# ScalarE issues the two stores of each expert block itself, and GpSimd leaves the expert rounds

**Trace summary.** The page is one execution under the profiler, slowest core; times in us unless marked ns, Lnnn a source line. Parts: engine busy times, 40 slices in busy tenths (PEclk is TensorE's granted clock), DMA queues, the critical chain, the costliest instruction groups (busy, mean ns, idle before and its releaser), DMA issues. The chain is left out here.

```text
span 2272.4 us, 29748 instructions
## 1 busy us (share of the span) xinstructions
PE 2119.6 (93%) x10294; PEld 1221.9 (54%) x10295; DVE 888.0 (39%) x1822; ACT 697.2 (31%) x1188; POOL 109.6 (5%) x195
## 2 busy tenths in 40 slices
PE   6999999999899999999679999999997999999993
PEld 4777677788633333333267776777885333333331
DVE  4685575435511111111348755834454111111112
ACT  3346644232211111111234476431322111111110
POOL 3000000000000000000200000000000000000002
PEclk9999999999899999999879999999998999999997
DMA  9622122225489999999912222221353999999994
GB/s 283 264 75 75 38 75 75 74 87 197 173 337 425 423 421 425 422 421 425 330 63 75 75 75 73 75 76 69 117 197 131 415 424 423 422 424 422 421 424 185
DMA packets 121661, 547.28 MB, mean 241 GB/s; under 512 B 16288, under 2 KB 18528, under 8 KB 105040
## 3 DMA queue, kind: packets, MB, share of 16 engines
q1 hardware_dynamic: 107168, 497.06, 54.5%
q0 software_dynamic: 14176, 49.09, 5.9%
q10 hardware_dynamic: 240, 0.09, 0.0%
HBM read 511.87 MB, written 36.44 MB: 241 GB/s over the span
## 5 line engine op out<-in xcount | busy, mean ns | idle before, releaser
L783 PE MATMUL bank<-hT_r,ring_r 128*128 128x512 f32 x1632 | 534.7, 401 | 13.4 <-DVE ring_r L1176 7.7
L783 PEld LDWEIGHTS bank<-hT_r,ring_r 128*128 128x128 f32 x1632 | 310.1, 190 | 95.0 <-issue 29.4
L783 PE MATMUL bank<-X_r,ring_r 128*128 128x512 f32 x816 | 321.1, 393 | 0.0
L1176 DVE TENSOR_TENSOR ring_r<-ring,ring_r 128x1024 fp32r<-128x1024 f32 x166 | 201.6, 1222 | 136.7 <-ACT ring_r L935 133.3
L1406 DVE TENSOR_TENSOR hT<-hT,bank 128x256 f32<-128x256 f32 x64 | 27.0, 421 | 569.6 <-ACT hT L1077 569.6
L828 PE MATMUL bank<-hn,PT 128*64 128x512 f32 x1056 | 242.8, 602 | 4.4 <-DVE PT L1370 4.4
L860 PE MATMUL bank<-ring,hT 128*64 128x512 f32 x1024 | 225.3, 592 | 1.9 <-DVE hT L1380 1.9
L860 PE MATMUL bank<-mix,hT 128*64 128x512 f32 x1024 | 225.2, 592 | 0.0
L935 ACT ACTIVATE ring_r<-ring 128x1024 fp32r<-128x1024 f32 x166 | 172.8, 1052 | 56.1 <-PE bank L783 35.4
L783 PEld LDWEIGHTS bank<-X_r,ring_r 128*128 128x128 f32 x816 | 155.3, 190 | 34.1 <-issue 3.6
L828 PEld LDWEIGHTS bank<-hn,PT 128*64 128x64 f32 x1056 | 77.3, 139 | 157.6 <-issue 155.2
(11 more groups left out here) (190 smaller groups left out, 2346.1 us busy)
## 6 DMA issues: line engine op xcount, KB each, us to landing
mix<-in_w_up SPq DMA_DIRECT2D x32, 2048.0 KB, 18.1
mix<-in_w_gate SPq DMA_DIRECT2D x32, 2048.0 KB, 13.7
ring<-in_w_up SPq DMA_DIRECT2D x32, 2048.0 KB, 17.9
ring<-in_w_gate SPq DMA_DIRECT2D x32, 2048.0 KB, 12.8
ring<-in_w_down SPq DMA_DIRECT2D x32, 2048.0 KB, 15.2
mix<-in_w_down SPq DMA_DIRECT2D x32, 2048.0 KB, 16.0
ring<-in_w_in SPq DMA_DIRECT2D x28, 2048.0 KB, 7.9
results_by_slot<-hT POOLq DMA_DIRECT2D x128, 128.0 KB, 6.3
```

The lines of the kernel that those rows point to most:

```text
L783: ins = pe.matmul(ps[:, :], stationary, moving, start=first and j == 0, stop=last and j == 2)
L1176: dv.tensor_tensor(w_r, w, hi.bitcast(F32), ALU.subtract).then_inc(lo_done, 1)
```

**Old kernel.**

| what | before |
|---|---|
| time, median of 3 runs | 2276.31 us (2275.39 to 2276.6) |
| profiled execution: time / span | 2274.03 us / 2272.4 us |
| busy share of the span: TensorE, VectorE, ScalarE, GpSimd | 93%, 39%, 31%, 5% |
| 900 to 1000 us (expert rounds): busy TensorE / ScalarE / GpSimd | 98.02 / 19.25 / 7.38 us |
| the same stretch: granted clock of TensorE, DMA rate | 1.00, 423 GB/s |
| start of two successive rounds' last copy by ScalarE | 947.30 us, 962.54 us |
| a store of a half block by GpSimd, 128 KB: issue, median issue to landing | 528 ns, 6.3 us |
| ScalarE's three transfer issues at the start of the kernel | 0.42, 0.44, 0.45 us |
| TensorE from 28 to 40 / 40 to 60 / 60 to 80 / 80 to 100 us: busy | 12.00 / 16.44 / 19.44 / 19.75 us |

**Computes.**

```python
def mixer_layer(x, norm_g, w_in, q_gain, k_gain, sinks, w_br_a, w_br_b, w_out, bias):
    h = rms_norm(x, norm_g)
    proj = h @ w_in                      # (512, 1024) @ (1024, 7424)
    aq, ak, av, rq, rk, rv, rg, gate_a, gate_b = jnp.split(proj, IN_SPLITS, axis=-1)
    ya = sliding_attention(aq, ak, av, q_gain, k_gain, sinks, bias) @ w_br_a
    yb = retention(rq, rk, rv, rg) @ w_br_b      # rotary on rq and rk
    merged = jax.nn.sigmoid(gate_a) * ya + jax.nn.sigmoid(gate_b) * yb
    return x + merged @ w_out

def hier_moe(x, norm_g, w_rg, w_re, w_gate, w_up, w_down):
    h = rms_norm(x, norm_g).reshape(t, d)
    # top group of 4, top 2 of its 8 experts, weights buf_w; rows sorted by expert
    xb = h[buf_tok].reshape(nb, MOE_BLOCK, d)
    def expert_block(args):
        xblk, e = args
        return (jax.nn.silu(xblk @ w_gate[e]) * (xblk @ w_up[e])) @ w_down[e]
    yb = lax.map(expert_block, (xb, block_e)).reshape(buf, d)
    y = jax.ops.segment_sum(yb * buf_w[:, None], buf_tok, num_segments=t)
    return x + y

for l in range(2):
    x = mixer_layer(x, ...)
    x = hier_moe(x, ...)
```

**Change tried.** ScalarE waits for its own copy and issues the two stores of the block. GpSimd no longer waits and stores in each round; it adds up the number of blocks and waits for the last copy and the last store before it gathers. The first count of 16 on `y_out` no longer comes from the first zero transfer but from ScalarE, which then waits for `zeroed` before its loop over the layers.

```diff
--- before.py
+++ after.py
@@ -544,12 +544,10 @@
             zero = rot[:, :, :].rearrange("p a t -> p (a t)")
             for i in range(MAXBLK * BLK // P):
 
-                pl.dma_start(ybuf[i * P:(i + 1) * P, :], zero).then_inc(y_out if i == 0 else zero_out, 16)
+                pl.dma_start(ybuf[i * P:(i + 1) * P, :], zero).then_inc(zero_out, 16)
             cnt = pl.alloc_register("pl_blocks")
             pl.reg_mov(cnt, 0)
-            glob = pl.alloc_register("pl_row")
-            pl.wait_ge(zero_out, 16 * (MAXBLK * BLK // P - 1))
-            pl.wait_ge(y_out, 16)
+            pl.wait_ge(zero_out, 16 * (MAXBLK * BLK // P))
             pl.sem_inc(zeroed, 1)
             for l in range(DEPTH):
                 def W(s, per, c):
@@ -563,18 +561,12 @@
                 pl.dma_start(gains[:, 1, :], ffn_norm[bass.ds(l, 1), :].to_broadcast([P, D])).then_inc(gain2_in, 16)
                 W(routed, 1, 1)
                 pl.sem_inc(passed_pl, 1)
-                pl.reg_mov(glob, 0)
                 with pl.Fori(0, NE) as e:
                     nb = pl.value_load(nblk[0:1, bass.ds(e, 1)], min_val=1, max_val=8)
-                    with pl.Fori(0, nb):
-                        c = pl.snap(cnt)
-                        g = pl.snap(glob)
-                        pl.wait_ge(y_done, c + 1)
-                        for h in range(2):
-                            pl.dma_start(ybuf[bass.ds(g * BLK, BLK), 512 * h:512 * (h + 1)],
-                                         yrow[BLK * h:BLK * (h + 1), :]).then_inc(y_out, 16)
-                        pl.reg_add(cnt, cnt, 1)
-                        pl.reg_add(glob, glob, 1)
+                    pl.reg_add(cnt, cnt, nb)
+                c = pl.snap(cnt)
+                pl.wait_ge(y_done, c)
+                pl.sem_inc(passed_pl, 1)
                 c = pl.snap(cnt)
                 pl.wait_ge(y_out, c * 32 + 16)
                 pl.sem_inc(passed_pl, 1)
@@ -893,6 +885,9 @@
             prep = ac.alloc_register("ac_prepared")
             ac.reg_mov(cnt, 0)
             ac.reg_mov(prep, 0)
+            glob = ac.alloc_register("ac_row")
+            ac.sem_inc(y_out, 16)
+            ac.wait_ge(zeroed, 1)
             for l in range(DEPTH):
                 def W(s, per, c):
                     ac.wait_ge(s, l * per + c)
@@ -1069,6 +1064,7 @@
                     ac.reg_add(prep, prep, 1)
 
                 take_rows()
+                ac.reg_mov(glob, 0)
                 with ac.Fori(0, NE) as e:
                     nb = ac.value_load(nblk[0:1, bass.ds(e, 1)], min_val=1, max_val=8)
                     with ac.Fori(0, nb):
@@ -1078,7 +1074,13 @@
                         take_rows()
                         ac.wait_ge(y_full, c + 2)
                         ac.wait_ge(y_out, c * 32 + 16)
+                        g = ac.snap(glob)
                         ac.activation(yrow, bank[4][:, :], ACT.Copy).then_inc(y_done, 1)
+                        ac.wait_ge(y_done, c + 1)
+                        for h in range(2):
+                            ac.dma_start(ybuf[bass.ds(g * BLK, BLK), 512 * h:512 * (h + 1)],
+                                         yrow[BLK * h:BLK * (h + 1), :]).then_inc(y_out, 16)
+                        ac.reg_add(glob, glob, 1)
                         ac.reg_add(cnt, cnt, 1)
 
 
```

**After the run.** The edit cost 2.8% of the run time.

| what | before | changed |
|---|---|---|
| time, median (lowest to highest) | 2275.85 us (2275.34 to 2276.6, 4 runs) | 2339.16 us (2338.48 to 2341.37, 4 runs) |
| ratio to before, 95% interval | | 1.028 (1.0262 to 1.0297) |
| profiled execution: time / span | 2274.03 / 2272.4 us | 2341.37 / 2339.6 us |
| busy TensorE / GpSimd | 2119.6 / 109.6 us | 2121.2 / 43.7 us |
| first squares of ScalarE | 9.06 us | 77.70 us |

The profiled pair lies 67 us apart and the medians 63 us: the profiled execution of before was 1.8 us under its median, that of the changed kernel 2.2 us over it. TensorE's busy time hardly moved, so the loss is idle time. Every execution told of here ran at a mean granted clock of 0.97 to 0.98, except one of the ten with the late wait (first experiment), which took 3001.29 us at 0.69 and is in no ratio; without it the median of that kernel is 2272.14 and not 2272.55 us.

The account below looks back on a forecast made before the run. The prediction took TensorE to set the pace of the expert rounds, and ScalarE's early wait for the zeros to delay everything at the start. Sum: 2276.3 + 75 - 1.2 - 2 = 2348 us, range 2341 to 2354.

Parts of the forecast that it names:

- The main cause: Before ScalarE's layer loop: its new wait for `zeroed` delays first squares and TensorE's projection work, +75 us.
- when the zeros end: At the start: zeros in at about 83.5 us, as one 2 MB weight load (about 5 us) no longer competes.
- The waits that vanish: At the start: ScalarE's 1.24 us wait for the first weights goes, as they will long be there; -1.2 us.
- The rounds keep their length: Expert rounds: TensorE sets the pace at 15.24 us; ScalarE's two issues, about 0.9 us, hide before a wait over 4 us.
- The rival in which traffic of DMA bounds the rounds: 64 rounds: GpSimd's slower queue cost them; about 20 us gained, leaving about 2328 us; chances faster 0.01, same 0.01.
- The other rival: Expert rounds: stores in a hardware queue lengthen each, 0.1 us each giving 6 us; no chance of its own given.
- The gain of the stores: Last store of each layer: issuing straight behind ScalarE's copy saves about 1 us, twice; -2 us.

Follow-up runs that it names:

- first experiment: The changed kernel with ScalarE's wait for the zeros moved from before its layer loop to just before its first expert round: 2272.55 us, ratio 0.999 (0.998 to 1.0).

**Why the prediction was right in its cause and 9 us too high in its size.**

**The main cause was named and holds.** The prediction said that ScalarE's new wait for the zeros, which stands before its loop over the layers, holds up the first squares and all of TensorE's projections, and that nothing wins the time back. The trace has ScalarE idle for 67.49 us in front of the first squares, which come at 77.70 us and not at 9.06. With the wait moved to just before the first expert round, and all else of the change kept, the kernel took 2272.55 us against 2274.91 us before; with the wait alone added to the kernel before, it took 2343.37 us. With 8 transfers of zeros in place of 24 the changed kernel took 2318.05 us, so the wait is as long as the zeros' bytes make it. The kernel became slower by 63.3 us, 2275.85 to 2339.16, because of where one wait stands.

**The step that failed: when the zeros end.** The prediction let the zeros land at about 83.5 us and ScalarE start at about 84, 75 us late. It took the end of all DMA traffic in the kernel before, 88 us, for the end of the zeros, and subtracted one load of weights of 2 MB, 5 us. But from 83 us on that traffic was another load of weights, issued at 79.7 us: from 83 to 89 us SyncE's queue moved 1.92 MB and GpSimd's 0.03 MB. The last zeros had landed at 84.8 us before (issued at 45.8, landed 39.0 us later), and in the changed kernel they landed at 77.6 us, 7.2 us sooner. Of this, 5.0 us is the load issued at 47.7 us (2.10 MB at 419 GB/s), which is held back when ScalarE stands still, since TensorE then frees no slot; 0.8 us is that GpSimd issued the zeros at 32.97 and not at 33.73 us; 0.8 us that 0.34 MB less of the first weights was left to move after 28 us; about 0.6 us is left, and the second load, which had moved 0.16 MB by 83 us, can be 0.4 us of it. So the one load was priced rightly, and the date from which it was subtracted was some 3.5 us too late. ScalarE started at 77.70, a delay of 68.64 and not 75 us: 6.4 of the 8.5 us by which the forecast of the loss (71.8 us) lies over the measured one. With two more loads of 2 MB, both moving beside the zeros, the squares came at 87.79 us and the kernel took 2348.95 us, 9.8 us more than the changed kernel. By the Trainium skill, page "DMA: Bandwidth & Descriptors", section "Issuing engines are not separate DMA queues", transfers of all issuing engines run on the same 16 DMA engines and interleave; the trace agrees, with 10.1 us for these 4.19 MB that SyncE issues between GpSimd's.

**The waits that vanish: right.** The prediction took off 1.2 us, ScalarE's wait for the first weights. At ScalarE's split of these weights the shift is 67.30 us (24.87 to 92.17), so 1.34 us went there. By the first copy of a projection it is 66.52 us (35.95 to 102.47): 0.8 us more, which came from fewer slow matmuls, told in the last section. That part belongs to this execution: with the wait alone the same stretch had more slow matmuls than the kernel before.

**The rounds keep their length: right.** TensorE sets the pace, and the 32 rounds of the first layer are 15.24 us each in both kernels. The rival in which traffic of DMA bounds the rounds and GpSimd's queue costs them time is ruled out by this: they did not become shorter without GpSimd's stores. ScalarE's two issues took 1.24 us, not 0.9, and were hidden: 2.13 us of waiting for TensorE is left behind them, where 4.3 us were before. The other rival, rounds lengthened by the stores in a hardware queue, would have shown in the kernel whose wait stands behind the first mixer and whose ScalarE stores, and that one is not slower than before (2272.55 against 2274.91 us). The same section of that page of the Trainium skill says that issuing from other engines saves only the issuing engine's time; the trace agrees for the rounds, as the stores' median landing went from 6.3 to 7.6 us and no round of the first layer felt it.

**The gain of the stores: about right in size, by luck.** The prediction took off 2 us, 1 us at each layer's end, for a gather that starts sooner. With the wait behind the first mixer the kernel was 2.4 us faster than before (ratio 0.998 to 1.0, at the edge of the noise), but copy to gather shrank by only 0.62 us (5.12 to 4.50) in the second layer, and in the first layer nothing of it was left: the first gather instruction itself took 1.91 us in place of 1.01, and VectorE's first sum began 12.47 us after the copy (1183.42 to 1195.89), where it was 11.77 us (1114.92 to 1126.69). The rest is at the very end of the program, 2.5 us, told in the last section. The prediction did not have it.

**Where the time lies in the traces.** Along the two profiled executions, whose spans differ by 67.2 us, the shift is +68.6 us at the first squares, -2.1 to the first copy of a projection, +2.0 to the first round of the first layer, 0.0 in that layer's rounds, +2.1 to the last copy of the second layer, -0.9 from there to the last store of results (0.6 of it at the first gather), and -2.5 from that store to the end. The medians differ by 63.3 us, so some 4 us of the 67.2 belong to these two executions and not to the change. The two middle terms can be such: the changed kernel's execution has a stretch from 330.5 to about 333.9 us at the lower level of TensorE's granted clock (0.50), where the matmuls are 0.43 and not 0.23 us apart, and the 1.1 us in its last five rounds. No run shows what brings them about.

**What to carry to other kernels.**

When an engine takes over a job that another engine had prepared, the wait for that preparation moves into the new engine's stream and holds up everything behind it there: put it directly before its first use, here some 600 us later, where it is free. To date the end of a background transfer in the changed kernel, list every transfer that shared the DMA engines with it and ask of each whether its own trigger still comes in time; one that no longer does gives back the bytes that it moved before that transfer ended, at the full rate. And take the end of the transfer from its own landings or its own queue: the end of all traffic can be that of a load that came behind it, here 88.1 against 84.8 us.

**What the runs showed that was not expected.**

**The end of the program depends on what GpSimd has issued.** The span ends well after the last store of results, whose bytes have landed some 3 us after it is issued. From that issue to the end of the span it is 10.8 us in the kernel before and in the one with the wait alone (GpSimd stores), 8.3 us in the changed kernel and in those with the late wait and with two more loads (ScalarE stores), and 7.0 us with 8 transfers of zeros. The last store in four of them (before, changed, wait alone, eight zeros), and the software queue's packets in the same order, from their pages:

```profile
2261.62 0.53 POOL L590 DMA_DIRECT2D out_x<-X  x1 [2.22 <-DVE X L1104]
```

```profile
2331.29 0.53 POOL L582 DMA_DIRECT2D out_x<-X  x1 [2.22 <-DVE X L1106]
```

```profile
2331.01 0.53 POOL L590 DMA_DIRECT2D out_x<-X  x1 [2.22 <-DVE X L1105]
```

```profile
2310.20 0.53 POOL L582 DMA_DIRECT2D out_x<-X  x1 [3.06 <-DVE X L1106]
```

```profile
q0 software_dynamic: 14176, 49.09, 5.9%
```

```profile
q0 software_dynamic: 8032, 32.30, 3.8%
```

```profile
q0 software_dynamic: 14176, 49.09, 5.7%
```

```profile
q0 software_dynamic: 5728, 23.92, 3.0%
```

The spans end at 2272.4, 2339.6, 2341.8 and 2317.2 us. So 6144 packets fewer go with 2.5 us, and 2304 fewer again with 1.3 us. Six kernels agree in this; what the time is spent on is not shown by the profile, and no run tests it, so that the packets are the cause stays open.

**The first matmuls of a projection start slow, for a stretch that varies.** Timeline of TensorE, kernel before:

```profile
27.93 0.77 PE L783 MATMUL bank<-hT_r,ring_r 128*128 128x512 f32 x1 [4.08 <-DVE X_r L1198]
28.50 0.63 PE L783 MATMUL bank<-X_r,ring_r 128*128 128x512 f32 x1
28.92 1.06 PE L783 MATMUL bank<-hT_r,ring_r 128*128 128x512 f32 x2
...
32.76 0.63 PE L783 MATMUL bank<-hT_r,ring_r 128*128 128x512 f32 x2
33.23 0.39 PE L783 MATMUL bank<-X_r,ring_r 128*128 128x512 f32 x1
```

of the changed kernel:

```profile
95.22 0.77 PE L775 MATMUL bank<-hT_r,ring_r 128*128 128x512 f32 x1 [2.73 <-DVE X_r L1200]
...
98.34 0.43 PE L775 MATMUL bank<-X_r,ring_r 128*128 128x512 f32 x1
98.60 0.63 PE L775 MATMUL bank<-hT_r,ring_r 128*128 128x512 f32 x2
```

and of the kernel with the wait alone:

```profile
96.12 0.77 PE L783 MATMUL bank<-hT_r,ring_r 128*128 128x512 f32 x1 [2.73 <-DVE X_r L1199]
...
102.23 0.64 PE L783 MATMUL bank<-hT_r,ring_r 128*128 128x512 f32 x2
102.70 0.40 PE L783 MATMUL bank<-X_r,ring_r 128*128 128x512 f32 x1
```

The matmuls start about 0.43 us apart until 32.76 us in the first (11 of them), until 98.34 us in the second (7) and until 102.23 us in the third (14), and 0.23 us apart after that. Four slow ones fewer are 0.8 us, which is the gain found above. The pause ahead of them does not explain it: TensorE had idled 4.08 us in the first and 2.73 us in both others. The granted clock reads 1.00 in these stretches, but 0.43 us is also the distance of the same matmuls in the changed kernel where it reads 0.50 (at 332.38 and 332.81 us), the lower of its two levels of 1.2 and 2.4 GHz. So their pace is that of the lower level, and why it lasts longer in one execution than in another stays open.
